# Loading x first, transposing it before its norm, and splitting the last weight transfer

## What was changed

The loads of conv_w, of the seven small vectors beside g_mix and of w_router go from ScalarE's queue to SyncE's, behind the first two pieces of w_in. Three small loads of GpSimd go behind its constants. TensorE transposes x as loaded. The reciprocal norm of each token is put on a diagonal, and a matmul with ones spreads it as a row over all partitions; ScalarE copies the row out. VectorE then makes hT chunk by chunk, from the transposed x, g_mix per channel and that row; the first projection waits chunk by chunk. The transposes of the conv weights go behind the second projection. The last matrix's third transfer (rows 6 and 7, 1 MB) becomes two of one row each, and the second `sum_of_squares` goes ahead of the second output half.

```diff
--- before.py
+++ after.py
@@ -86,7 +86,7 @@
 ROW_PARTS[6] = [(0, 1), (1, 2), (2, 4), (4, 6), (6, 8)]
 for _n in range(7, 2 * PAIRS):
     ROW_PARTS[_n] = [(0, 2), (2, 4), (4, 6), (6, 8)]
-ROW_PARTS[NM - 1] = [(0, 4), (4, 6), (6, 8)]
+ROW_PARTS[NM - 1] = [(0, 4), (4, 6), (6, 7), (7, 8)]
 
 
 ROWS_USED = {n: (0, 1, 5) if n == 0 else (1, 5) for n in range(PAIRS)}
@@ -172,6 +172,8 @@
         pt = attn[:, 6 * 4 * P:].rearrange("p (k s) -> p k s", k=3)
 
         vrows = attn[0:VROWS, 0:P]
+
+        diag, rstd_row = part(GATES0_, TT, P), part(GATES0_ + TT * P, T)
         cw = attn[:, P:P + C * KTAPS].rearrange("p (c k) -> p c k", c=C)
         glu_work = part(FREE0, 4 * T)
         sigb = glu_work.rearrange("p (a b t) -> p a b t", a=2, b=2)
@@ -271,6 +273,7 @@
         bank = [ctx.enter_context(nc.psum_tensor(f"bank{i}", [P, 512], f32)) for i in range(8)]
         Y = [[bank[2 * t + h] for h in range(2)] for t in range(TT)]
         A, B, G, DN = bank[4], bank[5], bank[6], bank[7]
+        ROW_BANKS = (7, 2)
         RESIDUAL_BANKS = ((3, 4), (5, 6, 7))
         ROUTER_BANKS = ((0, 1), (2, 0, 1))
         LOGIT_PARTS = [bank[4][:, T + t * P:T + (t + 1) * P] for t in range(TT)]
@@ -298,6 +301,7 @@
         z_out, gates_on = sem("z_out"), sem("gates_on")
         ln_sq, ln_std, ln_sig = sem("ln_sq"), sem("ln_std"), sem("ln_sig")
         exps, pt_out, ot_out = sem("exps"), sem("pt_out"), sem("ot_out")
+        diag_ready, row_done, row_out = sem("diag_ready"), sem("row_done"), sem("row_out")
         gmixT, vecsT, cwT, xTp = sem("gmixT"), sem("vecsT"), sem("cwT"), sem("xTp")
         vtr, s_done, pt_done, pv_done, ln_mean, ln_var = (sem("vtr"), sem("s_done"), sem("pt_done"), sem("pv_done"),
                                                           sem("ln_mean"), sem("ln_var"))
@@ -366,6 +370,13 @@
             w_in = t_in["w_in"].rearrange("(c p) n -> p c n", p=P)
             for n, col in enumerate(IN_COLS):
                 fetch(n, by_cols(n), w_in[:, :, col:col + COLS])
+                if n == 1:
+                    sp.dma_start(cwrows, t_in["conv_w"]).then_inc(cw_loaded, 16)
+                    for name, (row, rows) in VEC.items():
+                        if name != "g_mix":
+                            sp.dma_start(vrows[row:row + rows, :],
+                                         t_in[name].rearrange("(c p) -> c p", p=P)).then_inc(vecs_loaded, 16)
+                    sp.dma_start(wrt, t_in["w_router"].rearrange("(c p) e -> p c e", p=P)).then_inc(wrt_loaded, 16)
             for first, name in ((CONV0, "w_conv_out"), (ATTN0, "w_attn_out")):
                 w = t_in[name].rearrange("(c p) n -> p c n", p=P)
                 for i in range(NO):
@@ -412,7 +423,7 @@
             first_rows(4, 2, piece_done, FRONT)
             first_rows(5, 2, piece_done, FRONT)
             first_rows(5, 4, parts_done, TT)
-            sp.wait_ge(xh_ready, 2 * TT)
+            sp.wait_ge(xh_ready, TT)
             first_rows(5, 6, x_added, 1)
             for n in range(PAIRS, WHOLES[0]):
                 for lo, hi in parts_of(n):
@@ -467,9 +478,6 @@
             step(pool.memset(eps[:], EPS))
             assert own[0] == 3
             pool.memset(u[:, :, 0:KTAPS - 1], 0.0).then_inc(u_zero, 1)
-            pool.dma_start(sinks[:], t_in["attn_sinks"].partition_broadcast(P)).then_inc(small_loaded, 16)
-            pool.dma_start(brt[:], t_in["b_router"].partition_broadcast(P)).then_inc(small_loaded, 16)
-            pool.dma_start(geights[:], t_in["g_ffn"].rearrange("(p k) -> p k", k=MROWS)).then_inc(geights_loaded, 16)
             step(pool.memset(ones[:], 1.0))
             step(pool.memset(ones_h[:], 1.0))
             step(pool.memset(before[:], 1.0))
@@ -493,6 +501,10 @@
                 step(pool.affine_select(out=ehot[rows, 0:NE], in_=ehot[rows, 0:NE], compare_op=ALU.not_equal, fill=1.0,
                                         base=0, pattern=[[-1, NE]], channel_multiplier=1))
 
+            pool.dma_start(sinks[:], t_in["attn_sinks"].partition_broadcast(P)).then_inc(small_loaded, 16)
+            pool.dma_start(brt[:], t_in["b_router"].partition_broadcast(P)).then_inc(small_loaded, 16)
+            pool.dma_start(geights[:], t_in["g_ffn"].rearrange("(p k) -> p k", k=MROWS)).then_inc(geights_loaded, 16)
+
             pool.wait_ge(u_zero, 1)
             for i in range(N_GLUP // 2):
                 pool.wait_ge(z_out, 2 * i + 2)
@@ -512,13 +524,6 @@
 
             act.preload_act_table(ACT.Sqrt)
 
-            def load_vec(name):
-                row, n = VEC[name]
-                act.dma_start(vrows[row:row + n, :], t_in[name].rearrange("(c p) -> c p", p=P)).then_inc(vecs_loaded, 16)
-
-            act.dma_start(cwrows, t_in["conv_w"]).then_inc(cw_loaded, 16)
-            for name in ("b_in", "conv_b", "conv_ln_g"):
-                load_vec(name)
             act.wait_ge(consts, 3)
             for t in range(TT):
                 act.wait_ge(x_loaded[t], 16)
@@ -526,9 +531,10 @@
                 act.wait_ge(squares, t + 1)
                 act.activation(std[:, 0, t:t + 1], ss[:, 0, t:t + 1], ACT.Sqrt, scale=1.0 / D, bias=eps[:, 0:1]).then_inc(stds, 1)
 
-            for name in ("conv_ln_b", "b_conv_out", "b_attn_out", "g_ffn"):
-                load_vec(name)
-            act.dma_start(wrt, t_in["w_router"].rearrange("(c p) e -> p c e", p=P)).then_inc(wrt_loaded, 16)
+            for t in range(TT):
+                act.wait_ge(row_done, t + 1)
+                act.activation(rstd_row[:, t * P:(t + 1) * P], bank[ROW_BANKS[t]][:, 0:P], ACT.Copy).then_inc(row_out, 1)
+
             act.wait_ge(vecs_out, 2)
 
             def evacuate(n, dst, func=ACT.Identity):
@@ -731,25 +737,23 @@
                 dv.wait_ge(dve, own[0])
 
 
-            def normed_x(t):
+            dv.wait_ge(consts, 2)
+            for t in range(TT):
                 dv.wait_ge(stds, t + 1)
                 step(dv.reciprocal(rstd[:, 0, t:t + 1], std[:, 0, t:t + 1]))
-                dv.tensor_scalar(xh[:, t, :], x[:, t, :], rstd[:, 0, t:t + 1], None, ALU.mult).then_inc(xh_ready, 1)
-
-            normed_x(0)
-            normed_x(1)
-
-            dv.wait_ge(gmixT, 1)
-            dv.tensor_copy(vecs[:, 0:C], bank[6][:, 0:C]).then_inc(vecs_out, 1)
+                dv.tensor_scalar(diag[:, t, :], ident[:], rstd[:, 0, t:t + 1], None, ALU.mult).then_inc(diag_ready, 1)
+                if t == 0:
+                    dv.wait_ge(gmixT, 1)
+                    dv.tensor_copy(vecs[:, 0:C], bank[1][:, 0:C]).then_inc(vecs_out, 1)
+
+
+            g0 = VEC["g_mix"][0]
             dv.wait_ge(vecs_out, 1)
-            g0 = VEC["g_mix"][0]
-            for t in range(TT):
-                for i in range(2):
-                    dv.wait_ge(xTp, 2 * t + i + 1)
-                    dv.tensor_tensor(hT[:, 4 * i:4 * i + 4, t * P:(t + 1) * P],
-                                     bank[2 * t + i][:].rearrange("p (c s) -> p c s", c=4),
-                                     vecs[:, g0 + 4 * i:g0 + 4 * i + 4].unsqueeze(2).to_broadcast([P, 4, P]),
-                                     ALU.mult).then_inc(hT_ready, 1)
+            dv.wait_ge(xTp, TT)
+            dv.wait_ge(row_out, TT)
+            for c in range(C):
+                dv.scalar_tensor_tensor(hT[:, c, :], bank[3 + c // 2][:, c % 2 * T:(c % 2 + 1) * T],
+                                        vecs[:, g0 + c:g0 + c + 1], rstd_row, ALU.mult, ALU.mult).then_inc(hT_ready, 1)
             dv.wait_ge(consts, 2)
             dv.reduce_sum(ident4[:], ident[:].rearrange("p (g e) -> p e g", e=NE), axis=X).then_inc(ident4_ready, 1)
             dv.wait_ge(vecsT, 1)
@@ -1087,8 +1091,8 @@
             dv.tensor_tensor(ysum[:, 1, 512:], Y[1][1][:], gfin[:, 512:], ALU.mult).then_inc(gain_on, 1)
             y_rstd(0)
             half_out(0, 0)
+            sum_of_squares(1)
             half_out(0, 1)
-            sum_of_squares(1)
             y_rstd(1)
             half_out(1, 0)
 
@@ -1097,29 +1101,22 @@
         def _(pe):
             pe.wait_ge(consts, 2)
 
-            def to_columns(src, t, banks, ready, done):
-
-                pe.wait_ge(ready, t + 1)
-                for i in range(2):
-                    for j in range(4):
-                        c = 4 * i + j
-                        last = pe.transpose(bank[banks[i]][:, j * P:(j + 1) * P], src[:, t, c * P:(c + 1) * P], ident[:])
-                    last.then_inc(done, 1)
-
-            to_columns(xh, 0, (0, 1), xh_ready, xTp)
-            pe.wait_ge(gmix_loaded, 16)
-            pe.transpose(bank[6][:, 0:C], vrows[0:C, :], ident[0:C, 0:C]).then_inc(gmixT, 1)
-            to_columns(xh, 1, (2, 3), xh_ready, xTp)
-            pe.wait_ge(cw_loaded, 16)
-            for c in range(C):
-                last = pe.transpose(bank[7][:, c * KTAPS:(c + 1) * KTAPS], cwrows[:, c * P:(c + 1) * P],
-                                    ident[0:KTAPS, 0:KTAPS])
-            last.then_inc(cwT, 1)
-            pe.wait_ge(hT_ready, 4)
-
-
-
```

(33 more changed lines are left out.)

## The computation

```python
h = x * rsqrt(mean(x*x, -1) + EPS) * g_mix        # rms_norm
z = h @ w_in + b_in                                # 1024 x 5376: GLU a and b, q, k, v, two gates
u = depthwise_conv(glu_a * sigmoid(glu_b), conv_w) # 31 taps, then layer norm, silu, w_conv_out
y_attn = sliding_window_attention(q, k, v, sinks) @ w_attn_out
x = x + (gate_conv * y_conv + gate_attn * y_attn) @ w_out
x = x + moe_ffn(rms_norm(x, g_ffn), ...)           # top 4 of 32 experts, 3 matrices of 4 MB each
return rms_norm(x, g_final)
```

## Where the time went without the edit

| what | value |
| --- | --- |
| time, median of 3 | 1181.02 us (1180.81 to 1181.11) |
| the profiled execution: its own time | 1180.81 us |
| the profiled execution: its span | 1179.1 us |
| TensorE busy | 1119.2 us (95%) |
| VectorE, ScalarE busy | 326.2 us (28%), 179.7 us (15%) |
| DMA: moved, mean rate | 441.69 MB, 375 GB/s |
| chain that ended last | PE 87%, DMA 9% |

### One profiled run, no edit

One profiled execution on the slowest core, in us unless ns is written; L12 is line 12 of the kernel. 1 busy time (PEld: TensorE's weight loads), 2 busy tenths in 40 slices (PEclk: granted clock), 3 DMA queues, 4 the chain that ended last, 5 costly groups with the idle time before them and its releaser, 6 DMA issues.

```text
span 1179.1 us, 13581 instructions
## 1 busy us (share of the span) xinstructions
PE 1119.2 (95%) x5309; PEld 528.9 (45%) x5309; DVE 326.2 (28%) x783; ACT 179.7 (15%) x350; POOL 29.8 (3%) x39
## 2 busy tenths in 40 slices
PE   6999999999999999999999999999999999999997
PEld 5888888864333333333333333333333333333332
DVE  2799974324111111111112111111111111111111
ACT  2111266132001101101011000011000000000011
POOL 2340000000000000000000000000000000000000
PEclk9999999999999999999999999999999999999999
DMA  9965426558999999999999999999999999999996
GB/s 281 348 185 165 142 105 250 215 219 327 421 425 427 434 432 430 431 431 434 432 430 431 432 432 430 434 434 428 432 434 431 430 434 431 431 431 434 432 424 258
DMA packets 53701, 441.69 MB, mean 375 GB/s; under 512 B 4135, under 2 KB 34089, under 8 KB 36520
## 3 DMA queue, kind: packets, MB, share of 16 engines
q1 hardware_dynamic: 51856, 439.89, 90.0%
q0 software_dynamic: 432, 0.95, 0.4%
q10 hardware_dynamic: 1384, 0.44, 0.2%
HBM read 440.08 MB, written 1.05 MB: 374 GB/s over the span
## 4 chain that ended last, share of the span: by engine, by line
PE 87%; DMA 9%; another core or an unknown queue 2%; DVE 1%; ACT 1%; issue 0%; SPq 0%; ACTq 0%; DVEq 0%
PE bank L1367 51%; PE bank L1136 17%; PE bank L1337 5%; PE bank L1322 4%; DMA arena<-in_w_up 4%; DMA arena<-in_w_down 4%; PE bank L1246 2%; PE bank L1401 2%; PE bank L1374 1%; PE bank L1329 1%; PE bank L1408 1%; DMA arena<-in_x 1%; PE bank L1159 1%; PE bank L1185 0%
## 5 line engine op out<-in xcount | busy, mean ns | idle before, releaser
L1367 PE MATMUL bank<-arena,x_columns 128*64 128x512 f32 x2080 | 468.3, 594 | 25.8 <-DMA arena<-in_w_up 24.1
L1367 PEld LDWEIGHTS bank<-arena,x_columns 128*64 128x64 f32 x2080 | 149.4, 137 | 299.8 <-issue 274.1
L1367 PE MATMUL bank<-arena,act_columns 128*64 128x512 f32 x992 | 219.1, 593 | 11.1 <-DMA arena<-in_w_down 11.1
L1136 PE MATMUL bank<-arena 128*128 128x256 f32 x928 | 205.9, 383 | 0.0
L1136 PEld LDWEIGHTS bank<-arena 128*128 128x128 f32 x928 | 177.2, 192 | 26.2 <-issue 1.7
L1367 PEld LDWEIGHTS bank<-arena,act_columns 128*64 128x64 f32 x992 | 76.2, 137 | 150.7 <-issue 150.7
L784 DVE SCALAR_TENSOR_TENSOR arena<-arena x240 | 97.1, 483 | 0.2
L1009 DVE TENSOR_SCALAR bias_selector<-ones_bf,expert_onehot 96x64 bf16<-96x64 bf16 x32 | 7.6, 237 | 272.3 <-PE bank L1329 272.3
L1023 DVE TENSOR_SCALAR gate_clipped<-bank 128x512 f32<-128x512 f32 x32 | 22.2, 692 | 208.7 <-PE bank L1367 208.7
L1027 DVE TENSOR_SCALAR hidden<-bank 128x512 f32<-128x512 f32 x32 | 22.1, 692 | 188.0 <-PE bank L1367 188.0
L1337 PE MATMUL bank<-y_block,scatter 64*128 64x512 f32 x248 | 61.5, 614 | 0.0
(11 more groups left out here) (185 smaller groups left out, 476.6 us busy)
## 6 DMA issues: line engine op xcount, KB each, us to landing
arena<-in_w_up SPq DMA_DIRECT2D x25, 4096.0 KB, 50.7
arena<-in_w_down SPq DMA_DIRECT2D x25, 4096.0 KB, 50.9
arena<-in_w_gate SPq DMA_DIRECT2D x24, 4096.0 KB, 49.7
arena<-in_w_in SPq DMA_DIRECT2D x21, 1024.0 KB, 11.9
arena<-in_w_gate SPq DMA_DIRECT2D x10, 2048.0 KB, 12.2
arena<-in_w_up SPq DMA_DIRECT2D x9, 2048.0 KB, 12.3
arena<-in_w_down SPq DMA_DIRECT2D x8, 2048.0 KB, 15.9
arena<-in_w_gate SPq DMA_DIRECT2D x12, 1024.0 KB, 7.7
```

Of the source, the lines that this page charges most:

```text
L1136: last = pe.matmul(bank[n % 3][:, j * T:(j + 1) * T], w[:, c, j * P:(j + 1) * P], src[:, c, :], start=(c == 0), stop=(c == C - 1))
L1367: last = pe.matmul(dst[h * CAP:(h + 1) * CAP, :], lhs(row), cols(rows[:, row, :], h), start=(row == 0), stop=(row == MROWS - 1))
```

## Expected

TensorE's chain of waits bounds the start, the expert weight stream the end. Front 5.6 - 0.2 - 0.5 = 4.9 us, plus 0.9 and 0.15 at the end, together 5.9: 1175.1 us, range 1172.8 to 1178.3.

## Timing with the edit

Change in run time: -0.38%.

The changed kernel takes 1177.14 us (median of 6 runs, 1174.52 to 1177.54); the kernel before took 1180.91 us in runs beside it. The ratio is 0.9962, 95% interval 0.9952 to 0.9972. The profiled execution took 1177.03 us, its span is 1175.2 us against 1179.1.

What follows compares the result with a forecast made beforehand.

Steps and rivals of the forecast that it cites:

- x lands at 7 to 8 us, the first projection starts 5.6 us earlier: Kernel start: second half of x lands at 7 to 8 us, not 11.2; first projection starts at 10.5 to 11.
- Behind x 3.3 us to the first projection, 5.5 before: Kernel start: norm, transposes and copies between x landing and first projection shrink from 5.5 to about 3.3 us.
- The first projection takes 9.8 us, or a little more: Front: the first projection, 9.81 us before, takes the same or a little more, 0.2 us lost.
- The small loads in the weight queue come in time: Front: held unlikely that they delay the convolution by 8 us (kernel then about 1183 us); chance of slower 0.02.
- The second projection as before: Front: no term for a change in the second projection's length; later projections were given as 6.9 us.
- Conv-weight transposes 0.5 us: Front: the eight conv-weight transposes return behind the second projection and cost 0.5 us.
- What the start gains arrives whole: Start to end: a start gain moves the front and expert stream, so all of it, 4.9 us, reaches the time.
- Tail 1.05 us: Kernel end: 4 instead of 8 matmuls behind the last landing save 0.9 us, the reordered sum of squares 0.15.

## Looking back

### Why the prediction was right, and where its steps were wrong

The kernel got 3.8 us faster (1180.91 to 1177.14 us), since x and the first weights no longer share the DMA engines with small loads. With every small load put back, and all the rest of the change kept, it took 1181.79 us beside 1181.11 before: that is the main cause. Of the 3.8 us, 3.1 come from the start and 0.8 from the tail. The faster start was worth 9.4 us at the end of the first projection; most of it was lost again at once, in a wait of TensorE for the small vectors and in a slow clock behind it, and the prediction had neither. I had forecast 5.9 us of gain, 1175.1 us.

**x lands at 7 to 8 us, the first projection starts 5.6 us earlier.** It was better than that: by 5.5 us ScalarE had begun on the second half, where it began at 11.25 before, and the projection started at 9.94 us, 6.7 us earlier. What held x back was mostly one load, conv_w. With only conv_w moved in the kernel before, ScalarE squared the second half of x at 6.46 us in place of 11.25, and the kernel took 1178.76 us beside 1181.11. conv_w has 31 rows of 4 KB, and where it runs alone in the changed kernel (14 to 15 us) the DMA share is 0.06, one engine of 16, at 25 GB/s. The Trainium skill, "DMA: Bandwidth & Descriptors", section "Why a DMA increments its semaphore by 16 and not by 1", says that a load from these queues is split over the largest number up to 16 that divides its slowest dimension, with 127 partitions on one engine as an example; 31 is prime, and the trace agrees with its 0.06. The Trainium skill, same page, section "Queues, rings and completion order", says that an engine's semaphore write lands only behind all its earlier writes, "across its queues"; this fits an x on SyncE's queue that waits for a conv_w on ScalarE's. No run spread conv_w over more engines, so that the single engine is the reason is inferred.

**Behind x 3.3 us to the first projection, 5.5 before.** Too small: from the square of the second half to the first projection pass 4.4 us (5.50 to 9.94). In the kernel before with only conv_w moved they are 6.1 us, so transposing beside the norm and the row product save about 1.7 us once x is early. With the loads put back they save nothing: the projection then waits for its own weights until 15.97 us and takes 10.10, and the expert stage begins at 283.39 us, against 283.06 before the change.

**The first projection takes 9.8 us, or a little more.** Wrong by 2.8 us against the 10.0 of the forecast, in favour of the change: it took 7.17. In the kernel before, its first dozen records or so (16 to 22 us) came at about 3 per us and the later ones at 5.5. The granted clock reads 1.00 in both stretches, although the slow rate is the one that the changed kernel shows at 0.50. I can't settle from these rows when the array is at full rate at the start; the changed kernel's TensorE had worked from 4.17 us with one gap of 1.36 us, the other's from 9.58 with one of 1.95 us. Nor does the change ensure it: in the profile of a kernel with the same start (conv_w behind the vectors, bias products spread) the first projection took 8.70 us, its first records, to about 13 us, again at about 3 per us. Of five profiled kernels with the new order of loads and the new norm path, four took 7.1 to 7.2. These 2.7 us were luck for the forecast, and no run shows what sets them. The Trainium skill, "TensorE: Matmul & The Clock Gate", section "Seeing it yourself", warns that clock events of a trace have been seen to be unreliable; here record lengths and the clock disagree at 16 to 22 us and agree at 20 to 26 us of the changed kernel.

**The small loads in the weight queue come in time.** This is the step that failed. I had looked at the convolution, which stayed unhurt (TensorE's wait for what follows it is 0.6 us in both kernels), and had put the chance down as small "behind two pieces only". But TensorE itself needs the seven vectors between its first two projections, and they stood behind conv_w on its one engine. They landed at 20.3 us, and TensorE idled 3.25 us. With conv_w put behind them they were there by 16.9 us, and TensorE did not wait.

**The second projection as before.** The prediction took this for granted, without a term for the clock. Behind the 3.25 us of idling the granted clock fell from 2.4 to 1.2 GHz and the second projection took 8.78 us in place of 7.09: 1.7 us. With 24 transposes put into the wait, the clock held and the projection took 7.10 us. But with the bias products of the expert stage spread and nothing else altered, TensorE idled 2.76 us at this place and the clock held too. So the fall does not follow each time, and that idling causes it rests on few profiles. The Trainium skill, same page, section "What's actually happening", says that half clock is the default and activity releases it; the trace agrees with 0.50 at 22 to 24 us, behind the idle stretch, and not with the 1.00 that it reads before TensorE's first record.

**Conv-weight transposes 0.5 us.** 0.6 us. The sum of the start is then 6.7 + 2.7 - 3.25 - 1.7 - 0.6 = 3.85 us, near the 3.5 read at the third projection, where 4.9 had been forecast.

**What the start gains arrives whole.** Nearly so in the profile of the change: 3.46 us at 280 us, 3.10 at 1102. As a rule it is wrong. With conv_w behind the vectors the expert stage began another 5.2 us earlier and the time fell by 1.2 us only. The clock went to half during 8 records on 32 partitions near 312 us, which add the down biases to the sums, and those records and the next projection took 3.35 us longer. With the same records spread through that projection, the clock stayed at 1.00 and the kernel took 1172.08 us, 8.6 below the kernel before beside it; with them in one piece it took 1175.98 us, 5.1 below. In one piece they were followed by a fall of the clock in four of six profiled kernels, not in the one before and not in the changed one; spread, in none of two. Two of the four falls came within these records, the other two 0.4 and 0.7 us behind them. So few profiles don't exclude chance; the times (8.6 against 5.1 us below) speak for the spreading. The changed kernel's own runs reach from 1174.52 us, at a mean clock of 0.999, to 1177.54 at 0.997. That the slower ones hold one or both of the falls is an inference; only one of them was profiled, and it held the first fall and not the second.

**Tail 1.05 us.** 0.8 us measured, from the same step of the stream to the end of the span. The parts were not run apart.

So the total, 3.8 us in place of 5.9, came as near as it did partly by luck: a start better than forecast by 4.0 us (1.1 in its beginning, 2.9 in its rate, where 0.2 of loss had been forecast), and 4.95 us of losses that had no term (3.25 of waiting, 1.7 of clock).

### What to carry to other kernels

A load's cost to its neighbours is not its size: look in the stretches for a DMA share of one engine in sixteen, give such a load a place where nobody waits for what stands behind it in the queue, and count for each load who needs it first. When TensorE is made to start earlier, follow the gain through the stages by one repeated step of the chain, with the granted clock beside it: behind a wait of 3.25 us here another 1.7 us were lost, and in four of six profiled kernels as much or more behind a few microseconds of products on few partitions. Neither came each time. Where a run's mean clock varies by 0.004 between executions, one profile shows one of the cases only.

### What the runs showed of the hardware that I had not expected

- 124 KB in 31 rows held the second half of x (512 KB) back by almost 5 us although it was issued on another queue (11.25 against 6.46 us), and moved at about 25 GB/s when alone.
- The granted clock fell to 0.50 while TensorE was busy without a gap: during 8 records on 32 partitions (309 to 313 us, with conv_w behind the vectors). It was back at 1.00 by 319 us.
- The weight stream slowed behind that fall, from 418 to 339 GB/s, in a stage in which TensorE waited for no transfer until 683 us. It dipped so, by stretches of 3 us, in three of the four kernels with a fall (to 268, 339 and 388 GB/s between 315 and 330 us) and stayed at 410 or more in the fourth and in the four without. A late freeing of buffers would explain it; no run tests that.
- The first projection took 7.14 us in one profile and 8.70 in another of kernels with the same start, with a granted clock that reads 1.00 in both.
